# A decoder layer on eight cores: 64 bytes of descriptor scratch, and nine instead of seven permanent weight buffers

**Trace summary.** How to read it: one execution, slowest core, us unless ns; L and a number is a source line. 1 busy time by engine, 2 the same in 40 slices (tenths; PEclk the granted TensorE clock), 3 DMA queues, 4 the chain that set the end, 5 groups by cost and what they waited for, 6 DMA issues and landing times.

```text
span 703.9 us, 8348 instructions; the slowest of 8 cores (695.1 to 703.9 us)
## 1 busy us (share of the span) xinstructions
PE 660.0 (94%) x3073; PEld 433.9 (62%) x3073; DVE 593.4 (84%) x782; ACT 529.0 (75%) x683; POOL 0.9 (0%) x7
## 2 busy tenths in 40 slices
PE   3899999999999999979999999999999989898983
PEld 2456688669869755545565756666666555455652
DVE  3678953987789999769899989999999887888998
ACT  3689855785677777687897879788888777777883
POOL 0000000000000000000000000000000000000000
PEclk9989999889989898878888988888888988989898
DMA  8999999998599999999999999999999999999970
GB/s 252 339 343 340 344 332 333 343 341 279 159 304 306 341 342 344 345 331 343 344 340 342 333 343 338 340 345 340 338 339 342 342 331 344 339 338 342 337 255 34
DMA packets 31525, 225.35 MB, mean 320 GB/s; under 512 B 3507, under 2 KB 3507, under 8 KB 4539
## 3 DMA queue, kind: packets, MB, share of 16 engines
q1 hardware_dynamic: 31485, 224.83, 94.6%
HBM read 224.29 MB, written 0.52 MB: 319 GB/s over the span
## 4 chain that ended last, share of the span: by engine, by line
PE 56%; DMA 24%; DVE 15%; ACT 3%; issue 1%; SPq 1%; ACTq 0%; DVEq 0%
PE ps L980 53%; DMA raw<-w_all 24%; DVE w_lo L563 10%; DVE ff L769 2%; ACT w_hi L323 2%; SPq L287 1%; PE ps L1006 1%; PE ps L1067 1%; DVE z_stat L792 0%; DVE z L790 0%; PE ps L1034 0%; PE ps L1059 0%; DVE least L623 0%; PE ps L1015 0%; DVE z L889 0%
## 5 line engine op out<-in xcount | busy, mean ns | idle before, releaser
L563 DVE TENSOR_TENSOR w_lo<-raw,w_hi 128x1024 fp32r<-128x1024 f32 x424 | 501.0, 1220 | 74.6 <-ACT w_hi L323 72.8
L323 ACT ACTIVATE w_hi<-raw 128x1024 fp32r<-128x1024 f32 x424 | 437.0, 1057 | 121.9 <-PE ps L980 78.1
L980 PE MATMUL ps<-w_hi,x_hi 128*66 128x512 f32 x352 | 149.6, 425 | 2.8 <-issue 2.0
L980 PE MATMUL ps<-w_hi,x_lo 128*66 128x512 f32 x352 | 148.7, 422 | 0.0
L980 PE MATMUL ps<-w_lo,x_hi 128*66 128x512 f32 x352 | 119.2, 423 | 2.9 <-DVE w_lo L563 2.9
L980 PE MATMUL ps<-w_hi,ext_hi 128*68 128x512 f32 x160 | 68.2, 426 | 12.5 <-ACT w_hi L323 12.5
L980 PEld LDWEIGHTS ps<-w_lo,x_hi 128*66 128x66 f32 x352 | 51.6, 150 | 43.0 <-DVE w_lo L563 9.0
L980 PEld LDWEIGHTS ps<-w_hi,x_hi 128*66 128x66 f32 x352 | 52.7, 150 | 39.1 <-issue 4.6
L980 PEld LDWEIGHTS ps<-w_hi,x_lo 128*66 128x66 f32 x352 | 52.9, 150 | 34.6 <-issue 1.2
L980 PE MATMUL ps<-w_hi,ext_lo 128*68 128x512 f32 x160 | 67.5, 422 | 0.0
L980 PE MATMUL ps<-w_lo,h_t 128*128 128x512 f32 x176 | 60.3, 426 | 5.5 <-DVE w_lo L563 4.9
(11 more groups left out here) (165 smaller groups left out, 550.7 us busy)
## 6 DMA issues: line engine op xcount, KB each, us to landing
raw<-w_all SPq DMA_DIRECT2D x202, 1024.0 KB, 27.7
raw<-x_scores SPq DMA_DIRECT2D x4, 1024.0 KB, 27.4
raw<-x_sums SPq DMA_DIRECT2D x4, 1024.0 KB, 16.6
raw<-w_all SPq DMA_DIRECT2D x4, 512.0 KB, 19.3
consts<-const_in SPq DMA_DIRECT2D x1, 840.0 KB, 13.4
ext_raw<-x_ext_t SPq DMA_DIRECT2D x1, 544.0 KB, 5.7
x_rows<-x_tok SPq DMA_DIRECT2D x1, 528.0 KB
out<-z SPq DMA_DIRECT2D x2, 256.0 KB, 2.0
```

What stands on the lines that cost most here:

```text
L323: act.activation(w_hi[s][:, :], raw[SLOT[n]][:, HW * (i % 2):HW * (i % 2) + HW], ACT.Copy).then_inc(half_hi, 1)
L563: dve.tensor_tensor(w_lo[s][:, :], raw[SLOT[n]][:, HW * (i % 2):HW * (i % 2) + HW], w_hi[s][:, :].bitcast(F32), ALU.subtract).then_inc(hal ...
L980: return pe.matmul(dst, left, right, start=start, stop=stop)
```

**Starting point.**

- measured, median of 3: 698.33 us (695.45 to 715.37)
- profiled execution, slowest core (core 3): span 703.9 us (all cores 695.1 to 703.9)
- busy: PE 660.0 us (94%), DVE 593.4 (84%), ACT 529.0 (75%)
- DMA: 225.35 MB, mean 320 GB/s; the main queue takes 94.6% of 16 engines' span
- GB/s by slice of 17.6 us: 332 to 344 up to 158 us; then 279, 159, 304, 306; from 229 us to 669 us 331 to 345; then 255, 34
- chain that ended last: PE 56%, DMA 24%, DVE 15%

**Reference program.**

```python
proj = jnp.einsum('bsd,dn->bsn', x, w_in)            # 3*1024 + 4*1024 + 8 columns
y_conv = c_b * causal_dwconv(c_c * c_h, w_sc_conv)
h = mlstm_chunkwise(q, k, v, i_pre, f_pre)            # 4 heads of 256
y_mlstm = sigmoid(o) * head_layer_norm(h, mh_gain)
x = layer_norm(alpha * x + concat(y_conv, y_mlstm) @ w_out, ln1_g, ln1_b)
hid = causal_dwconv(x @ w_up, w_ffn_conv, b_ffn_conv) # 2 * 5632 columns
x = layer_norm(alpha * x + (silu(gate) * val) @ w_down, ln2_g, ln2_b)
```

**Change tried.** The Bacc program reserved the default descriptor scratch for the GpSimd DMA queue, which the kernel doesn't use; it now reserves 64 bytes. The weight buffers start at byte 192 in place of 16512, and the number of permanent slots RAW goes from 7 to 9. What lies behind the buffers moves by 64 bytes.

```diff
--- before.py
+++ after.py
@@ -89,7 +89,7 @@
 
 
 
-RAW, EARLY, LATE, LAST, SPLIT = 7, 4, 4, 2, 4
+RAW, EARLY, LATE, LAST, SPLIT = 9, 4, 4, 2, 4
 SLOTS = RAW + EARLY + LATE + LAST
 EARLY_TO = (CC // 2 + 1, OUT // 2 + 6, V // 2 - 4, N_TILES)
 LATE_FROM, LAST_FROM = OUT // 2 + 5, OUT // 2 + 12
@@ -116,7 +116,8 @@
     CONSTS += -(-_size // 8) * 8
 
 
-WR = 16512
+SCRATCH = 64
+WR = SCRATCH + 128
 RA = WR + (RAW - 2) * TW * 4 + SPLIT * 2 * HW * 4
 RT = RA + 34816
 RB = RT + 2 * TW * 4
@@ -1222,7 +1223,7 @@
         }
         in_maps.append({**shared, **{k: np.ascontiguousarray(v) for k, v in own_in.items()}})
 
-    nc = bacc.Bacc("TRN2", target_bir_lowering=False, num_devices=CORES)
+    nc = bacc.Bacc("TRN2", target_bir_lowering=False, num_devices=CORES, dynamic_dma_scratch_size=SCRATCH)
     args = []
     for name, shape in _SHAPES:
         assert in_maps[0][name].shape == shape, name
```

**Outcome.** The kernel now needs 2.6% more time.

| | before | after |
|---|---|---|
| measured median | 698.12 us (695.45 to 715.37, 4 runs) | 715.88 us (714.94 to 719.48, 4 runs) |
| ratio to before | | 1.0259 (1.0235 to 1.0284) |
| profiled execution, slowest core | 703.9 us | 713.2 us |
| granted TensorE clock, by core | 0.860 to 0.893 | 0.965 to 0.975 |
| PE / DVE / ACT busy | 660.0 / 593.4 / 529.0 us | 635.0 / 592.5 / 525.0 us |

The change makes the kernel 17.8 us slower. One of the four runs before (715.37 us) and some of the later ones were in a slower state of the chip, with a die behind: the ratios leave such runs out and the medians beside them don't, so the two need not agree to the last digit.

A forecast was written before the change was run, and what follows sets the result against it. DMA traffic was taken to bound the end: from 236 us, 464 + 2 + 3 us of loads to about 705 us, plus a 22 us tail, gives 727 against 703.9 us; 23 us on 698.3 predicts 721.5 us, range 713 to 729.

The forecast's parts named there:

- The buffers' deal: At x_rows: tile 60 becomes the last in early buffer 0, so look-ahead shrinks from eleven tiles to two.
- The bound: At the kernel's end: DMA traffic, 225 MB at some 340 GB/s, sets the end.
- 464 + 2 + 3: After 236 us: 464 us for 157.8 MB at 340 GB/s, 2 us to start again, 3 us for slower slices.
- The tail: From the last tile's landing to the kernel's end: stays at 22 us.
- The rival: After 236 us: engines set the end, buffers hide most of the delay, about 700 us; no separate chance given.
- The time of the wait's end: Ahead of x_rows: tile 60's split comes at 235 to 236 us, paced by TensorE, and doesn't move.
- The sum: Whole kernel: profiled end 727 us in place of 703.9, so 23 us on the measured 698.3 us: 721.5 us.
- The two buffers: Load queue around 170 to 240 us: two tiles further ahead would seem to gain 2 x 3.1 us = 6 us.

**Why the prediction was right, and which term was off.**

**The main cause.** The kernel is slower because a wait in the single, ordered load queue now ends later than the loads behind it need. With nine permanent buffers the least-recently-used table deals tile 60 to the buffer whose room x_rows takes. SyncE waits 32.2 us for that tile to be split, with nothing issued, and tiles 62 and on, whose buffers come free in that time, wait behind x_rows. In the kernel before, that wait alone (x_rows held until tile 60 is split) took the time from 706.55 to 728.67 us, ratio 1.0273, against 1.0259 for the whole change. With the change kept and tile 60 dealt elsewhere the ratio to before was 0.9968 (0.9933 to 1.0002); with the table kept and x_rows issued nine tiles later it was 1.0003.

**The buffers' deal: right.** The forecast worked out that the look-ahead at x_rows (how many tiles lie between the one whose split it waits for and the next load) falls from eleven tiles to two. With eight buffers (tile 56, look-ahead six) the kernel was 5.2 us slower than before, with nine 16.7 us, on the same chip.

**The bound: right.** The forecast took the transfers for what sets the end, so that time lost by the queue is lost for good. After the change the chain is DMA for 49%. From 225.6 us to the last landing at 690.85 us took 465 us; the forecast said 464 + 2 + 3 = 469. The tail is 713.2 - 690.85 = 22.4 us, as forecast. The rival, that the delay is hidden by engines that set the end, is not what happened; a small part was hidden only where the clock is low. There the queue lost (1700 - 185 - 201 - 318 - 3 - 225) x 18.2 us = 14.0 MB with the wait alone, against (1700 - 276 - 164 - 314 - 317 - 329) x 17.6 us = 5.3 MB with seven buffers at the moved addresses and no other change. The difference of 8.7 MB is 26 us at 340 GB/s, and the medians differ by 21.8 us. Without the long wait TensorE sets the end on that chip (the chain is PE for 76% and DMA for 13%), and with it the chain is PE for 56% and DMA for 28%: some of the queue's lost time only used up what it had to spare.

The Trainium skill, in DMA: Bandwidth & Descriptors, Specifications, gives a limit of some 358 GB/s for a core's reads from HBM. The trace agrees with its order: 339 GB/s over 226 to 691 us, with the DMA engines busy for 0.99 of it.

**The time of the wait's end: off by 10 us.** The forecast read from the profile before that tile 60 would be split at 235 to 236 us (in that profile it was at 234.4 us), and said that "this time doesn't move". It came at 225.6 us. TensorE sets the pace up to there, and its granted clock was 1.00 (the 2.4 GHz level) from 0 to 225 us, against 0.92 over the first 210 us of the profile before. The same matmul, w_hi by x_hi of 66 columns into 512, took 401 ns in place of 425 on average over the span. With the low clock the forecast holds within 3 us: with the wait alone, at 0.857 to 0.905, x_rows went out at 238.25 us.

**The sum: 23 us forecast, 17.8 us measured.** As a point in time, the forecast end of 727 us lies 13.8 us behind the measured 713.2 us: 10.4 us by the wait's end and 3.8 us by the stretch from there to the last landing, less 0.4 us by the tail. But the forecast added only the difference to its profile, 23 us, to a median of 698.3 us, though that profile's own span was 703.9 us. The profile and the median belong to two conditions, and the faster one shortens the kernel before as well, so that some 8 of the 13.8 us cancelled. The rest is the 5.6 us between 721.5 and 715.88 us. That the time lies inside the range of 713 to 729 us is in part luck.

By condition: on the chip granted 0.84 to 0.91 the kernel before took 706.55 us and the wait alone cost 22.1 us; on the one granted 0.96 to 0.99 it took 697.39 us and the change cost 16.7 us. With the long wait the kernel is 14.6 us shorter on the faster chip, most of it because tile 60 is split 12 us sooner (226.16 against 238.25 us); the kernel before is only 9.2 us shorter. The way from the split of tile 51 to that of tile 60 is hardly shorter (27.8 us in the profile before, 27.2 us after), so it isn't a shorter wait that makes the delay smaller. Where the kernel before gains less from the clock stays open, as no profile shows it at the high one.

**The two buffers: no gain in the kernel's time, some on half of the cores.** The forecast named 6 us that two more buffers would seem to bring, and its sum didn't count on them. With the long wait taken away, by tile 60 dealt to another buffer, the kernel's time stayed (707.92 against 706.55 us). The cores of the die granted 0.89 did gain, from 700.1 to 695.5 us; those of the die granted 0.85, which set the time, did not. There TensorE was busy for the whole of 400 to 660 us and the chain that ended last is PE for 78%, so loads that come sooner had nothing to shorten, as far as the trace tells. The queue itself moved 1.8 MB more at 160 to 180 us and 1.5 MB less at 230 to 240 us, since the load of tile 69 waits until TensorE is done with tile 59, which doesn't move with the number of buffers. With x_rows issued nine tiles later neither die gained, and that stays open. Whether a gain shows at the higher clock wasn't tried.

**The scratch and the addresses: nothing.** With seven buffers at the moved addresses the kernel took 706.92 us against 706.55 us. The Trainium skill, in SBUF — State Buffer, SBUF size: 192, 224, or 256?, counts the 16 KiB of scratch as a ring for descriptors that software makes. The trace agrees in that all loads here go through SyncE's hardware queue (q1 hardware_dynamic), which moved its tiles at the same rate with 64 bytes in its place (319 GB/s over the span, 320 before).

**What to carry to other kernels.**

When a buffer count changes, work out again which tile lands in which buffer, and above all which one is the last in any buffer that other data takes over: a least-recently-used deal turned two more buffers into a look-ahead of two tiles. In a queue that issues in order, one late wait holds up every load behind it, so put the load that must wait behind those that needn't, or close its buffer to new tiles in time. And more buffers gain only where the buffers are what the queue waits for and the transfers are what the slowest core waits for: list the queue's other waits first, and look at the cores of each die apart, since a gain on one half of the chip doesn't show in the time of the slowest core.

**What was not expected of the hardware.**

The same kernel takes 697.39 us on one chip and 706.55 us on another, 1.3% apart. The granted TensorE clock of its cores was 0.969 to 0.989 in five of seven runs on the first and 0.836 to 0.913 in 24 of 25 runs on the second, there about 0.85 on one die and 0.89 on the other. A profile and a median can belong to different ones of these, and durations of a stretch that TensorE paces (here, 225.6 or 238.25 us up to the split of tile 60) don't carry over from one to the other.
